# Casting a scan's small constant tiles in DRAM, group by group, and loading them from SyncE in the first item as well

### What does this kernel compute?

```python
def reference(x, ...):
    h = x
    for i in range(DEPTH):                      # DEPTH = 2
        u = rms_norm(h, mix_pre_norm[i])
        j = i // N_MIXERS
        if i % N_MIXERS == 0:
            mix = ssd_mixer(u, ...)
        else:
            mix = swa_sink_attention(u, ...)
        h = h + rms_norm(mix, mix_post_norm[i])
        f = sqrelu_mlp(rms_norm(h, ffn_pre_norm[i]), mlp_w_up[i], mlp_w_down[i])
        h = h + rms_norm(f, ffn_post_norm[i])
    return h

def ssd_mixer(u, w_in, conv_w, conv_b, dt_bias, a_log, d_skip, norm_w, w_out):
    ...
    xbc = jax.nn.silu(causal_depthwise_conv(xbc, conv_w, conv_b))
    ...
    y = ssd_chunked_scan(xs, dt, a, bmat, cmat)
    y = y + d_skip.astype(jnp.float32).reshape(SSD_N_GROUPS, SSD_HEADS_PER_GROUP, 1) * xs.astype(jnp.float32)
    ...
```

### Which lines change?

In item 0, at an early step of group g, GpSimd now issues two DMAs that cast group (g + 2) % 8 of both constants from DRAM to DRAM, f32 to bf16; the two large casts (1024 KB each by the count of the page) are gone. SyncE loads DI and cwd from the bf16 copies in item 0 too, for groups 2 to 7, at the step where it does so in later items. The tiles of groups 0 and 1 are still loaded and cast by GpSimd directly, but at its start: three of these loads (cwd of group 1, DI of groups 0 and 1) are issued with the first step or two of lane P. New semaphores tell the copies of each group apart. The lane table RUNS has the same 1616, 1056, 128 and 1094 steps of X, Y, P and B; single steps stand elsewhere, most of them by a few places. What each engine computes is the same.

`user_before(t, g)` names the group that used the same set of tiles before: (0, g - 2) in item 0 (none for g below 2), (0, 6) for (1, 0), else the group before.

```diff
--- before.py
+++ after.py
@@ -24,39 +24,39 @@
 
 
 RUNS = (
-    "PPPPPPPPXXPXXXXXXXPXXXXXXXXYXXYXYXXXYYXYYXXXXYXXXYYXXXXXXYXYYXYYXXYXXYXXYXXXYXXXXYXYXXYYXYXXYXYXXYYXYYXXYXXYXXXXXYYXYX"
...
+    "PPPPPPPPXXXPXXXXXXXXXXXXXXXXYXXYYXXXYYXYXXYXXYYXXXXXXYXXXYYXXYXYYXXYYXXXYXXXXYYXXXXXYYYYXXYYYYYXYXYXXYXYXXXXPXXXXXXYYY"
...
     "BBBBBBBBBBBBBBBBBBBBBBBBBBBBBBBBBBBBBBBBBBBBBBBBBBBBBBBBBBBBBB"
 )
 
@@ -338,7 +338,7 @@
 
         back_out = {"A": [count("back_outA%d" % i) for i in range(NA)],
                     "B": [count("back_outB%d" % i) for i in range(NB)]}
-        di_cast = count("di_cast")
+        g_cast = [count("g_cast%d" % i) for i in range(8)]
         cast_out = count("cast_out")
         cst_in, pcols_in, prep_in = count("cst_in"), count("pcols_in"), count("prep_in")
         wdt_in, matt_in, ind_in, bo_in = count("wdt_in"), count("matt_in"), count("ind_in"), count("bo_in")
@@ -356,6 +356,7 @@
         cs_in = [count("cs_in%d" % i) for i in range(2)]
         di_in = count("di_in")
         di_first = [count("di_first%d" % i) for i in range(2)]
+        di_early = [count("di_early%d" % i) for i in range(2)]
         pe = count("pe")
         init_v, init_a, init_p = count("init_v"), count("init_a"), count("init_p")
         ssa_set, sq_sum = count("ssa_set"), count("sq_sum")
@@ -364,8 +365,9 @@
         pn_mul, post_set = count("pn_mul"), count("post_set")
         relu_set, a_set = count("relu_set"), count("a_set")
         z_set, xr_act, xr_dve = count("z_set"), count("xr_act"), count("xr_dve")
-        cw_cast, cw_in = count("cw_cast"), count("cw_in")
+        cw_in = count("cw_in")
         cw_first = [count("cw_first%d" % i) for i in range(2)]
+        cw_early = [count("cw_early%d" % i) for i in range(2)]
         xc_set, xb_act = count("xc_set"), count("xb_act")
         xw_set = count("xw_set")
         g_set, e_set, mt_set = count("g_set"), count("e_set"), count("mt_set")
@@ -540,7 +542,7 @@
                         weights_done("A", wi)
                     yield
                 bk = [ps.take(E, "A", ("cv", t, g, i), (xc_set, (t, g, i))) for i in range(4)]
-                E.wait_ge(*((cw_in, (t, g)) if t else (cw_first[g % 2], g)))
+                E.wait_ge(*((cw_in, (t, g)) if t else ((cw_early if g >= 2 else cw_first)[g % 2], g)))
                 E.wait_ge(xr_dve, (t, g, "head"))
                 E.wait_ge(xr_act, (t, g, 2))
                 E.wait_ge(xr_dve, (t, g, 3))
@@ -611,7 +613,7 @@
                 def intra(p):
                     bk = ps.take(E, "A", ("ya", t, g, p), (yi_set, (t, g, p, "sum")))
                     E.wait_ge(xb_act, (t, g, p))
-                    E.wait_ge(*((di_in, (t, g)) if t else (di_first[g % 2], g)))
+                    E.wait_ge(*((di_in, (t, g)) if t else ((di_early if g >= 2 else di_first)[g % 2], g)))
                     E.wait_ge(mt_set, (t, g, 3))
                     for cc in range(2):
                         c = 2 * p + cc
@@ -1517,6 +1519,9 @@
                         for n, (rt, lt) in enumerate(((rhsG, lhsG), (rhsG2, lhsG2))):
                             ind_in.inc(e.dma_start(out=rt, in_=ind_d[:, 0:1024]), ("rhs", n), 16)
                             ind_in.inc(e.dma_start(out=lt, in_=ind_d[:, 1024:1280]), n, 16)
+                        cw_first[1].inc(e.dma_start(out=cwd2.rearrange("p a b -> p (a b)"), in_=cw_d[1]), 1, 16)
+                        for n, tile in enumerate((DI, DI2)):
+                            di_first[n].inc(e.dma_start(out=tile.rearrange("p j q -> p (j q)"), in_=di_d[n]), n, 16)
                     if 1 <= s < 5:
                         pre_chunk(("a", k), s - 1)
                     yield
@@ -1581,22 +1586,11 @@
                 u = U_CAST + 8 * (t - 2) + g
                 if U_CAST <= u < NU:
                     cast_out.inc(e.dma_start(out=wb_d[u], in_=ws_d[u]), u, 16)
-                if (t, g) == (0, 5):
-                    cw_cast.inc(e.dma_start(out=cwb_d.rearrange("g p f -> (g p) f"), in_=cw_d.rearrange("g p f -> (g p) f")), 0, 16)
-                if (t, g) == (0, 6):
-                    di_cast.inc(e.dma_start(out=db_d.rearrange("g p f -> (g p) f"), in_=di_d.rearrange("g p f -> (g p) f")), 0, 16)
-                for _ in range(5):
-                    yield
                 if t == 0:
-                    if last:
-                        E.wait_ge(pe, ("ya",) + last + (1,))
-                    di_first[g % 2].inc(e.dma_start(out=DI.rearrange("p j q -> p (j q)"), in_=di_d[g]), g, 16)
-                    if g < 7:
-                        if g:
-                            E.wait_ge(pe, ("cv", 0, g - 1, 3))
-                        cw_next = scan_set(0, g + 1)[6]
-                        cw_first[(g + 1) % 2].inc(e.dma_start(out=cw_next.rearrange("p a b -> p (a b)"), in_=cw_d[g + 1]), g + 1, 16)
-                for _ in range(8):
+                    q = (g + 2) % 8
+                    g_cast[q].inc(e.dma_start(out=cwb_d[q], in_=cw_d[q]), "cw", 16)
+                    g_cast[q].inc(e.dma_start(out=db_d[q], in_=di_d[q]), "di", 16)
+                for _ in range(13):
                     yield
 
             def ssd_b(t, g):
@@ -1827,15 +1821,18 @@
                                      (t, g, "r", i) if i == 0 else (t, g), 16)
                 for _ in range(9 - late):
                     yield
-                if t:
-                    E.wait_ge(pe, ("ya", t, g - 1, 1) if g else ("ya", t - 1, 7, 1))
-                    E.wait_ge(di_cast, 0)
-                    di_in.inc(e.dma_start(out=DI.rearrange("p j q -> p (j q)"), in_=db_d[g]), (t, g), 16)
-                if (t or g == 7) and (t, g) != (NT - 1, 7):
-                    E.wait_ge(pe, ("cv", t, g, 3))
-                    E.wait_ge(cw_cast, 0)
-                    cw_in.inc(e.dma_start(out=even_set[6].rearrange("p a b -> p (a b)"), in_=cwb_d[(g + 1) % 8]),
-                              (t, g + 1) if g < 7 else (t + 1, 0), 16)
+                if last:
+                    E.wait_ge(pe, ("ya",) + last + (1,))
+                    E.wait_ge(g_cast[g], "di")
+                    (di_in if t else di_early[g % 2]).inc(e.dma_start(out=DI.rearrange("p j q -> p (j q)"), in_=db_d[g]),
+                                                          (t, g) if t else g, 16)
+                nt, ng = (t, g + 1) if g < 7 else (t + 1, 0)
+                if nt < NT and (nt or ng >= 2):
+                    E.wait_ge(pe, ("cv",) + user_before(nt, ng) + (3,))
+                    E.wait_ge(g_cast[ng], "di")
+                    (cw_in if nt else cw_early[ng % 2]).inc(
+                        e.dma_start(out=scan_set(nt, ng)[6].rearrange("p a b -> p (a b)"), in_=cwb_d[ng]),
+                        (nt, ng) if nt else ng, 16)
                 for _ in range(8):
                     yield
 
@@ -2024,9 +2021,9 @@
                 E.wait_ge(d_out[c], (NITEM - 1, 0))
 
         programs = (tensor_program, scalar_program, vector_program, gpsimd_program, sync_program)
-        counts = [c for c in (cast_out, *back_out["A"], *back_out["B"], di_cast, cst_in, pcols_in, prep_in, wdt_in, matt_in, ind_in, bo_in, *wp_in, *wA_in, *wB_in, *cA_in, *cB_in,
-                              *h_in, *h_out, *d_in, *d_out, ev_set, dn_set, rsd_set, cs_out, *cs_in, di_in, *di_first, pe, init_v, init_a, init_p, ssa_set, sq_sum,
-                              rsa_set, rsp_set, rsg_set, u_set, ut_set, pn_mul, post_set, relu_set, a_set, z_set, xr_act, xr_dve, cw_cast, *cw_first, cw_in, xc_set,
+        counts = [c for c in (cast_out, *back_out["A"], *back_out["B"], *g_cast, cst_in, pcols_in, prep_in, wdt_in, matt_in, ind_in, bo_in, *wp_in, *wA_in, *wB_in, *cA_in, *cB_in,
+                              *h_in, *h_out, *d_in, *d_out, ev_set, dn_set, rsd_set, cs_out, *cs_in, di_in, *di_first, *di_early, pe, init_v, init_a, init_p, ssa_set, sq_sum,
+                              rsa_set, rsp_set, rsg_set, u_set, ut_set, pn_mul, post_set, relu_set, a_set, z_set, xr_act, xr_dve, *cw_first, *cw_early, cw_in, xc_set,
                               xb_act, xw_set, g_set, e_set, mt_set, yi_set, s_dve, sb_set, yg_set, yn_set,
                               yt_set, dt_act, dt_dve, tk_act, tk_dve, q_set, k_set, kv_dve, sel_set, mr_set, nm_set, p_set, pt_set,
                               esk_act, rden_set, ao_set, at_set, bo_set)]
```

More of the change, by code:

```diff
@@ L26 @@
 RUNS = (
-    "PPPPPPPPXXPXXXXXXXPXXXXXXXXYXXYXYXXXYYXYYXXXXYXXXYYXXXXXXYXYYXYYXXYXXYXXYXXXYXXXXYXYXXYYXYXXYXYXXYYXYYXXYXXYXXXXXYYXYX"
-    "XYXXXXYYXXXYXXXXPXXXYXXXYXXXXXXYXXYYYYXXPYYYYXYYXXXXXYYYYXYXXXYXYYXYYXXXXXYXXYYXXXYYYYXYXXXXYYYPXXXXYXXXYXYPPYYPYYYPYX"
-    "XXYYXYYPXYXXYYYYYYYYXYYXYXYYXXXXYXYYYYYYXYXYYXXYYXYXYYYXYYXXXXYYYXYXXXYYXXXXXXYXYXYXYXYXYXXYYXXBYYPBXXXYXBPBXBXYYXXXYY"
-    "XYBXBYXYXBXYYXBYXXYXBXXBXYXXBXYXXYYYBXXBXBXBXXYYYXXYYYXBBXXXBYBXXXXXYYXYYYBXBXXXYYXXXYXXBXYXBYXXXXYYXYYYYBYXYYYYBXPBXX"
@@ L31 @@
[L31 to L58, removed]
@@ L59 @@
```

(34 more changed lines are left out.)

### What does the profiler show before the change?

The page is one execution under the profiler, slowest core; times in us unless marked ns, Lnnn a source line. Parts: engine busy times, 40 slices in busy tenths (PEclk is TensorE's granted clock), DMA queues, the critical chain, the costliest instruction groups (busy, mean ns, idle before and its releaser), DMA issues.

```text
span 3859.9 us, 81548 instructions; the slowest of 8 cores (3843.2 to 3859.9 us)
## 1 busy us (share of the span) xinstructions
PE 3591.3 (93%) x26672; PEld 1857.8 (48%) x26672; DVE 2241.0 (58%) x4449; ACT 1858.3 (48%) x4514; POOL 343.8 (9%) x711
## 2 busy tenths in 40 slices
PE   6768989999999999999999999999999999999997
PEld 3434545545545555555545544444444444445443
DVE  5646645756745656756656647465555657474641
ACT  4635636636635645745736724343343434343421
POOL 2211110100101001010000000000000000000000
PEclk9979999999999999999999999999999999999999
DMA  9966777665667567566576475646565656656464
GB/s 198 193 169 198 192 226 204 208 219 156 197 218 199 160 202 212 171 218 204 165 232 193 130 239 181 219 153 202 176 234 181 220 181 201 210 166 229 153 214 146
DMA packets 240153, 749.58 MB, mean 194 GB/s; under 512 B 31904, under 2 KB 51232, under 8 KB 239008
## 3 DMA queue, kind: packets, MB, share of 16 engines
q1 hardware_dynamic: 225920, 683.57, 53.9%
q0 software_dynamic: 13824, 60.79, 9.9%
HBM read 702.80 MB, written 126.35 MB: 215 GB/s over the span
## 4 chain that ended last, share of the span: by engine, by line
PE 71%; DVE 10%; issue 8%; ACT 6%; DMA 3%; POOL 1%; DVEq 0%; SPq 0%; ACTq 0%; POOLq 0%
PE ps L451 28%; PE ps L516 19%; PE ps L473 8%; PE ps L564 5%; PE ps L551 2%; ACT arena L993 2%; PE ps L437 1%; DVE sb_aT L1498 1%; DVE sb_mr L1383 1%; ACT sb_rl L1077 1%; DVE ps L1380 1%; DMA sb_aT<-convw 1%; PE ps L577 1%; PE ps L686 1%; PE ps L652 1%
## 5 line engine op out<-in xcount | busy, mean ns | idle before, releaser
L451 PE MATMUL ps<-sb_uTB,sb_wB 128*128 128x512 bf16 x4096 | 948.2, 383 | 12.7 <-DVE sb_hbuf L1147 11.5
L516 PE MATMUL ps<-sb_wB,sb_aT 128*128 128x512 bf16 x4096 | 943.0, 381 | 6.1 <-DVE sb_aT L1498 3.9
L451 PE MATMUL ps<-sb_uTA,sb_wA 128*128 128x512 bf16 x2688 | 623.1, 382 | 13.4 <-DVE sb_hbuf L1190 4.2
L451 PEld LDWEIGHTS ps<-sb_uTB,sb_wB 128*128 128x128 bf16 x4096 | 386.1, 99 | 461.7 <-issue 55.7
L516 PEld LDWEIGHTS ps<-sb_wB,sb_aT 128*128 128x128 bf16 x4096 | 387.4, 98 | 456.3 <-issue 37.3
L1498 DVE TENSOR_TENSOR sb_aT<-sb_rl,ps 128x512 bf16<-128x512 bf16 x512 | 341.7, 684 | 242.0 <-ACT sb_rl L1077 241.1
L451 PEld LDWEIGHTS ps<-sb_uTA,sb_wA 128*128 128x128 bf16 x2688 | 257.7, 98 | 311.4 <-issue 37.6
L993 ACT ACTIVATE arena<-ps,sb_negm 128x128 bf16<-128x128 f32 x512 | 180.9, 365 | 443.1 <-DVE sb_esk L1387 435.6
L1077 ACT ACTIVATE sb_rl<-ps 128x512 bf16<-128x512 f32 x512 | 298.8, 600 | 175.2 <-PE ps L451 123.9
L473 PE MATMUL ps<-sb_wA,arena 128*128 128x512 bf16 x1536 | 353.0, 383 | 9.6 <-DMA sb_wA<-wstream 6.1
L819 ACT ACTIVATE sb_junk<-ps 128x512 bf16<-128x512 f32 x256 | 149.5, 599 | 403.4 <-PE ps L473 320.3
(11 more groups left out here) (194 smaller groups left out, 4392.9 us busy)
## 6 DMA issues: line engine op xcount, KB each, us to landing
sb_wB<-wbf SPq DMA_DIRECT2D x480, 512.0 KB, 4.1
sb_wA<-wbf SPq DMA_DIRECT2D x400, 512.0 KB, 5.2
sb_hbuf<-x SPq DMA_DIRECT2D x64, 512.0 KB, 6.8
h<-sb_hbuf SPq DMA_DIRECT2D x64, 512.0 KB, 5.7
sb_hbuf<-h SPq DMA_DIRECT2D x128, 256.0 KB, 5.5
sb_hbuf<-h SPq DMA_DIRECT2D x64, 512.0 KB, 6.0
wbf<-wstream POOLq DMA_DIRECT2D x42, 512.0 KB, 7.9
sb_wA<-wstream POOLq DMA_DIRECT2D x32, 512.0 KB, 12.6
```

Of the source, the lines that this page charges most:

```text
L451: m = e.matmul(bk, w3[:, f, j * 128:(j + 1) * 128], uT[:, f, :], start=(f == 0), stop=(f == 7))
L516: p = e.matmul(bk[c], aT[:, f, c * 128:(c + 1) * 128], w3[:, kk, :], start=(f == 0), stop=(f == 31))
```

### How fast was the old version?

| | us |
|---|---|
| median of 3 runs | 3870.47 |
| lowest and highest run | 3862.03, 3871.8 |
| the profiled execution, its time | 3861.94 |
| its span on the slowest core (3) | 3859.9 |
| PE (TensorE matmul) busy in that span | 3591.3 (93%) |
| DVE, ACT, POOL busy | 2241.0, 1858.3, 343.8 |
| DMA queue of GpSimd's casting DMAs (q0) | 60.79 MB, 9.9% of 16 engines' span |
| DMA queue of SyncE's DMAs (q1) | 683.57 MB, 53.9% |

### What was expected?

The prediction took TensorE to bound the kernel over the whole span, but not in item 0. Its terms, 13 + 4 + 1 - 2 - 3, gave about 13 us of gain, hence 3857 us, in a range of 3842 to 3873.

### Did it help?

The edit hardly moved the run time (+0.43%).

| | before | after |
|---|---|---|
| median, us | 3871.14 (6 runs) | 3884.55 (6 runs) |
| ratio | | 1.0043, 95% interval 1.0029 to 1.0056 |
| time of the profiled execution | 3861.94 | 3883.3 |
| span of the slowest core in it | 3859.9 (core 3) | 3881.8 (core 6) |

The change makes the kernel slower by 0.43%, some 17 us.

The account below looks back on a forecast made before the run.

Parts of the forecast that it names:

- Bound by TensorE, except in item 0: TensorE bounds the whole span, but in item 0, from 120 to 240 us, it is busy only 82.9 of 120 us.
- The wait for the last group's convolution diagonals goes: In item 0, TensorE's 13.1 us wait for group 7's diagonals was to vanish, a gain of 13 us.
- About 4 us for twelve casting loads less, and 1 or 2 us of clock: In item 0, plain loads replace twelve GpSimd casting loads, about 4 us; a shorter pause may return 1 or 2 us.
- Three more loads at the start, 2 us: Three more loads in GpSimd's queue at the start, where the pipeline is still empty, were to cost 2 us.
- After item 0 nothing but the order of steps changes: 0, give or take 6: After item 0 only step order changes, and TensorE has little idle time to be moved: 0 us, give or take 6.
- The way to the other side, SyncE held up and a less fitting order of steps, 3885 us: SyncE's waits hold up weight copies and reloads; with a less fitting order in later items, about 3885 us; slower 0.08.
- The chance of 0.08 for slower: For the whole kernel's time, the prediction gave 0.54 for faster, 0.38 for the same and 0.08 for slower.

### Why was the prediction wrong: the order of steps, and not the DMAs, set the time?

**The main cause.** The kernel became slower because of its new lane table, the order in which all five engine programs take their steps. The kernel before with nothing but the new table took 0.65% longer (ratio 1.0065, 1.0052 to 1.0078); the change with the old table took the time of before (0.9999, 0.9974 to 1.0023); so did the change with the old table from item 2 on (0.9995, 0.9975 to 1.0014). The span of the median core, as a median over executions, was 3851.7 us before, 3849.1 with the change's DMAs alone, 3874.5 with the new table alone and, in a session of its own, 3869.9 with both. So the order costs 21 to 23 us, and the DMAs give 3 to 5 of them back. In the traces, one execution of each, the order costs 19 us over the whole kernel with the change's DMAs and without them. By place, it costs 12.6 and 12.5 us from item 1 to item 7, of which nearly 4 are MLP work that the new order does later, and 9.3 and 9.5 us from there to the end.

**Bound by TensorE, except in item 0: right.** It is busy 93% of the span before and after, but 82.9 of the 120 us from 120 to 240 us before, and 90.3 after.

**The wait for the last group's convolution diagonals goes: right, but 13 us was too much.** The forecast took 13.1 us off for it. The wait is gone on all cores, but its size was read on one core: 13.1 us on core 3, which had the longest. On the eight cores it was 4.8 to 13.1 us, 9.8 at the median. In its place stands a smaller one near the start: TensorE waits for the cumulative sums (`cum_r`) up to 4.5 us with the change's DMAs and the old table and 2.2 to 6.4 us in the change, against 1.4 at most before.

**About 4 us for twelve casting loads less, and 1 or 2 us of clock: not seen as a gain of its own.** With the old table the change's DMAs gave 7.5 us up to item 1 and 5.9 us over the whole trace, and 2.6 us at the median core over all executions, all terms together; the forecast's sum was 13. The clock part may well have come: up to item 1 TensorE stands at half clock for 61.4 us at the median core, where it was 75.1, but no run separates it. The plain loads still run on the same DMA engines, which are at a share of 0.91 and 0.97 in the change from 120 to 200 us, where they were at 0.98 and 1.04, and SyncE's loads took 7.9 and 9.9 us (medians of the two constants) to land in item 0's odd tiles, not the 4.7 on which the forecast counted. The Trainium skill, "DMA: Bandwidth & Descriptors", section "Issuing engines are not separate DMA queues", says that DMAs from any engine end up on the same 16 engines and interleave; the trace agrees as far as these loads go, which were slower while those engines were full, though SyncE issued them.

**Three more loads at the start, 2 us: about the right size, cause not shown.** They land 27.2 to 27.5 us after their issue, and the wait for the cumulative sums is 2.2 us at the median core with the change's DMAs and the old table. That the loads cause it is argued from their place ahead of it and was not run; the new table without these loads has 2.2 us of it as well, and both together 5.5. On core 3 TensorE is busy 28.8 us from 40 to 80 us in the changed kernel, where it was 33.9; with the DMAs alone it is 35.1 and with the table alone 35.6, so that dip takes both.

**"After item 0 nothing but the order of steps changes: 0, give or take 6": this is the step that failed.** The order cost 19 to 23 us, some 18 of them behind item 1 (21.9 less the nearly 4 of moved work), where at most 6 were allowed. I had treated a reordering of steps as noise around nothing, because TensorE idles little in later items. But it idled 268.6 us of the span before (3859.9 less 3591.3 busy), 157 of them behind item 1, and 162 of the 268.6 are waits of 0.3 to 4 us for VectorE and ScalarE, which depend on the steps that stand between a producer and its consumer. In items 2 to 7 the changed kernel has 8 us more of them on the median core, at many places: ahead of the output projection 7.6 us against 2.5, of the product with the masked decays 9.3 against 7.4, of the product with the state 4.2 against 2.5, of the decay exponents 15.0 against 13.4. In the attention items the wait of the product with V for VectorE's masked transposes grows from 25.2 to 30.8 us (core 3, before and after):

```profile
PE ps L715 <- DVE arena L1398: 25.2, 20, 2.9
```

```profile
PE ps L717 <- DVE arena L1400: 30.8, 22, 3.0
```

From item 7 to the end idle time makes 7.1 of the 9.3 us; the rest goes with a clock that is at half for 69.2 us there, 62.7 before (medians of the cores).

**The way to the other side, SyncE held up and a less fitting order of steps, 3885 us: half of it came true.** The time was 3884.55. SyncE did wait for fresh casts, 11.8 us in its queue up to 240 us, but with the old table it waited 17.5 us for them, and that kernel is no slower than before. The less fitting order was the true half; that the figure was met to half a us, with SyncE's part counted in, is luck. The chance of 0.08 for slower was far too small for a change whose diff replaced about half the entries of the table (1882 of 3956 places differ).

**What the slowest core adds.** With the change's DMAs and the old table the metric gained nothing, because in three of six executions one pair of cores had a lower mean clock and ended last; in the traced one it was lowered in item 0. Executions without such a pair took 3854 to 3856 us, mostly 3858 to 3865 before. In the change such a pair ended last in all four. In the traced one cores 6 and 7 took 3881.8 and 3874.4 us and the other six at most 3869.4, so a part of the metric's 17 us is this pair's and not the order's; in the kernel with the table alone, three of five executions had no such pair and took 3879.85 to 3888.29 us, so the loss does not hang on it.

What stays open: which property of the table is the bad one. Two readings of the attention part were tried and both fell. Breaking up long runs of attention steps took the time to 3913.61 us; filling the short gaps before the product with V took it to 3892.78 us. A likely reason is that one table orders all engines: a step moved to help TensorE also moves VectorE's and ScalarE's work of that step, and with the gaps filled VectorE's wait for the product with V grew from 48.0 us (before) to 77.0 us. That is argued from these waits and not shown by a kernel that separates them. The price of an order is also more than the waits: with the long runs broken up, TensorE was at half clock for 38 us more at the median core and busy for 18 us longer. Why the items 2 to 7 lose was not tried, nor whether the change's DMAs make the lowered pair more frequent.

### What carries over to other kernels?

When one diff holds an optimisation and a new instruction order, run each alone; here the optimisation was worth 3 to 6 us and the order cost 19 to 23. In a kernel whose bottleneck engine waits in hundreds of gaps of a few microseconds, an order that was tuned is worth keeping, and a reordering is a term of the sum with a wide range of its own. Read a wait on all cores before it is put into a sum: the longest of eight was 13.1 us and the shortest 4.8, and a wait that goes away on all of them may still leave one pair of cores last.

### What did the runs show of the hardware?

The granted clock of TensorE has a level between the two, and it comes on a pair of cores. In the change, cores 6 and 7 had it for 138.3 and 140.8 us between 60 and 220 us, while the other six, two of them on the same die, never had it. Core 6, windows of 10 us (busy us, then the clock, DMA share, GB/s):

```profile
74.00:84.00 10.00, 10.00 (x71) 5.27 (x69) 6.31 (x12) 7.81 (x18) 2.45 (x4) 0.81 0.97 208
84.00:94.00 10.00, 9.20 (x132) 6.20 (x131) 6.50 (x17) 6.68 (x12) 1.52 (x3) 0.81 0.93 184
94.00:104.00 10.00, 9.87 (x68) 4.97 (x67) 7.70 (x13) 8.67 (x20) 2.42 (x4) 0.81 0.83 196
140.00:150.00 10.00, 10.00 (x61) 5.25 (x59) 6.56 (x14) 7.83 (x18) 2.46 (x4) 0.81 0.85 219
150.00:160.00 10.00, 9.43 (x131) 6.10 (x130) 6.70 (x16) 5.74 (x10) 3.67 (x7) 0.81 0.97 178
160.00:170.00 10.00, 8.98 (x65) 4.70 (x64) 5.34 (x8) 8.53 (x20) 1.34 (x3) 0.81 1.01 176
```

Two of the same windows of core 3:

```profile
84.00:94.00 10.00, 8.86 (x127) 5.08 (x124) 7.34 (x19) 7.25 (x13) 2.14 (x4) 1.00 1.03 233
94.00:104.00 10.00, 8.92 (x76) 5.40 (x77) 8.35 (x14) 8.90 (x21) 0.57 (x1) 1.00 0.99 164
```

The value is 0.81 in each window, and the clock records behind the windows hold it for up to 44 us on end, so it is no mixture of 1.2 and 2.4 GHz. The 64 products of L453 from 72.5 to 113 us took longer by about as much, first on core 6, then on core 3 (busy us, mean ns):

```profile
L453 PE MATMUL ps<-sb_uTA,sb_wA 128*128 128x512 bf16 x64 | 17.1, 436 | 0.1
```

```profile
L453 PE MATMUL ps<-sb_uTA,sb_wA 128*128 128x512 bf16 x64 | 14.1, 379 | 0.6 <-DVE arena L1239 0.6
```

The Trainium skill, "TensorE: Matmul & The Clock Gate", section "Seeing it yourself", describes a peak-current limiter that takes a whole die to 13/16 of the clock, a third state beside half and full. The level agrees with these rows (0.81). The reach does not: cores 4 and 5, on the same die as 6 and 7, have no record of it, and the rows decide here.

Of the eight traced executions three have this level: the change, its DMAs with the old table (cores 4 and 5), and the new table up to item 1 (cores 0, 1, 4 and 5). Of the executions that the ratios use, a pair with mean clocks of 0.976 or less was there in all 4 of the change, in 3 of 6 of its DMAs with the old table, in 3 of 10 with the new table up to item 1, in none of 8 with the new table in the attention items only, in 2 of 5 of the old DMAs with the new table, in 2 of 20 of the kernel before in that session and in none of its 10 in the two later ones. (The two kernels with altered attention items are left out: their mean clock is low without it.) Together that is 10 of 28 with the change's DMAs and 4 of 35 without. These counts do not tell what brings it on, as kernels with the same item 0 had it in 3 of 6 and in none of 8. A missing pause in item 0 is not needed for it: the kernel with the old DMAs and the new table still has the pause of 11.5 to 14.4 us.
